# First input projection of a two-block model: three column pairs with seven quarter products, and a slot table for the mixing tasks

## What was changed

The first projection's six token-major groups (two of attention values, two of GLA values, two of r_g) become three pairs with a fourth set of token sums (the sums and differences of token halves and contraction quarters that the seven products need). The order of the groups changes, and the tasks take their slots from a new table. The second block's slot table is changed too. Loads of three small GLA tensors move behind the first two loads of the attention bias, since the sums use their room first.

```diff
+FIRST_MIX = ["aq0", "ak0", "av0 av1", "aq1", "ak1", "rank", "gq0", "gk0", "gv0 gv1", "gr0 gr1"]
+FIRST_AT = {
+    "token_sums": 3, "sums_split": 4, "token_rest": 4, "scores 0": 12, "normalise 0": 13, "probs_turn 0": 15, "scores 1": 15,
+    "weigh 0": 17, "normalise 1": 17, "probs_turn 1": 18.5, "scores 2": 19, "normalise 2": 20, "weigh 1": 20.5,
+    "probs_turn 2": 21.5, "scores 3": 22, "weigh 2": 23, "normalise 3": 23, "probs_turn 3": 25, "weigh 3": 26.5,
+    "scores 4": 26.5, "rank_out": 27, "gate_logits": 28, "normalise 4": 28.5, "probs_turn 4": 30.5, "scores 5": 30.5,
+    "weigh 4": 31, "normalise 5": 31, "probs_turn 5": 32, "scores 6": 32, "normalise 6": 33, "gate_logs": 33, "weigh 5": 33.5,
+    "probs_turn 6": 35, "scores 7": 35, "normalise 7": 36, "weigh 6": 37, "probs_turn 7": 39.5, "gate_sums": 40,
+    "weigh 7": 40.5, "decay": 40.5, "gla_scores": 43.5, "gla_update01": 48.5, "gla_update2": 50.5, "gla_out0": 51.5,
+    "gla_out1": 55, "r_gate 0": 55.5, "r_gate 1": 57.5, "gla_norm": 57.5,
+}
 SECOND_AT = {
-    "token_sums": 1, "sums_split": 2, "token_rest": 2, "rope_in aq0": 3.5, "rope_sum aq0": 3.5, "rope_tables": 4,
+    "token_sums": 1, "rope_tables": 1, "sums_split": 2, "token_rest": 2, "rope_in aq0": 2.5, "rope_sum aq0": 3, "rope aq0": 4,
...
-        for h in range(2):
-            for n, (col, flipped) in enumerate(((qc, True), (kc, True), (vc, False))):
-                g = 3 * h + n
-                whole(w_in1, col + N * h, flipped, 0, g, xt0)
...
-        for n, (col, flipped, dst) in enumerate(g1):
-            whole(w_in1, col, flipped, 0, 7 + n, xt0)
-            then(28 + 4 * n, "evac_flipped" if flipped else "evac", 7 + n, dst)
...
+        xt0p = lambda x: [(turned, 4)] if x in ("g3", "v3") else [(turned, 3)]
...
+        for names in FIRST_MIX:
+            names = names.split()
+            if names == ["rank"]:
+                U_RANK = len(units)
+                unit(w_in1, gc + 2 * GW, RANK, True, 0, 0, DK, G_RANK, True, True)
+            elif len(names) == 2:
+                pair(w_in1, *(first_col[name] for name in names), 0, g, 3, *(first_dst[name] for name in names), xt0p)
+            else:
+                whole(w_in1, first_col[names[0]], True, 0, g, xt0)
+                then(len(units) - 1, "evac_flipped", g, first_dst[names[0]])
+            g += len(names)
+        for task, at in FIRST_AT.items():
...
+            then(at, name, *what)
...
+            dict(act=0, ready=(turned, 2), used=0, quad=view(9216, 2 * KU, T), sums=view(11264, 4, N), k0=2 * KU),
...
-                act.wait_ge(r_done, 4)
+                act.wait_ge(r_done, r_count(d.group))
...
             def ret_scores(h):
                 v.wait_ge(s_full, h + 1)
+                v.wait_ge(ret_tab_in, 48 * (h + 1))
...
-            for part in range(2):
-                pool.dma_start(up_aug[RANK * part:RANK * part + RANK, :], a["w_gla_gate_up"][0]).then_inc(small_in, 16)
-            pool.dma_start(up_aug[2 * RANK:2 * RANK + 1, :], a["b_gla_gate"]).then_inc(small_in, 16)
...
             for p in range(8):
+                if p == 2:
+                    pool.wait_ge(sums_done[3], 4)
+                    for part in range(2):
+                        pool.dma_start(up_aug[RANK * part:RANK * part + RANK, :], a["w_gla_gate_up"][0]).then_inc(small_in, 16)
+                    pool.dma_start(up_aug[2 * RANK:2 * RANK + 1, :], a["b_gla_gate"]).then_inc(small_in, 16)
```

More of the change, by code:

```diff
@@ L310, in build_two_blocks @@
         value_half, cross_read = twice("value_half"), twice("cross_read")
-        sums_done, sums_hi, sums_lo = ([sem(f"{name}{n}") for n in range(3)] for name in ("sums_done", "sums_hi", "sums_lo"))
+        sums_done, sums_hi, sums_lo = ([sem(f"{name}{n}") for n in range(4)] for name in ("sums_done", "sums_hi", "sums_lo"))
         pair_formed, pair_read = sem("pair_formed"), sem("pair_read")
@@ L394, in build_two_blocks @@
         xt0 = lambda q: [(turned, q + 1)]
-        qc, kc, vc = 0, AW, 2 * AW
-        for h in range(2):
-            for n, (col, flipped) in enumerate(((qc, True), (kc, True), (vc, False))):
-                g = 3 * h + n
-                whole(w_in1, col + N * h, flipped, 0, g, xt0)
[L400 to L410, removed]
-        for n, (col, flipped, dst) in enumerate(g1):
-            whole(w_in1, col, flipped, 0, 7 + n, xt0)
-            then(28 + 4 * n, "evac_flipped" if flipped else "evac", 7 + n, dst)
@@ new lines, in build_two_blocks @@
+        gc = 3 * AW + 2 * GKW
+        first_col = dict(aq0=0, aq1=N, ak0=AW, ak1=AW + N, av0=2 * AW, av1=2 * AW + N, gq0=3 * AW, gk0=3 * AW + GKW,
+                         gv0=gc, gv1=gc + N, gr0=gc + GW, gr1=gc + GW + N)
+        first_dst = dict(aq0=att_q[0], aq1=att_q[1], ak0=att_k[0], ak1=att_k[1], av0=att_v[0], av1=att_v[1], gq0=gla_q, gk0=gla_k,
+                         gv0=gla_v[:, :, 0:N], gv1=gla_v[:, :, N:2 * N], gr0=gla_r[:, :, 0:N], gr1=gla_r[:, :, N:2 * N])
+        G_RANK = 6
+        g = 0
@@ L428, in build_two_blocks @@
+        for task, at in FIRST_AT.items():
+            name, *what = task.split()
+            what = [3] if "sums" in name and name != "gate_sums" or name == "token_rest" \
+                else [G_RANK] if name in ("rank_out", "gate_logits") else [int(x) for x in what]
+            then(at, name, *what)
         for slot in after:
@@ L434, in build_two_blocks @@
         W1 = u
-        assert u == 49
         yt0 = lambda q: [(o_done, 4), (o_done, 8), (turned, 5), (turned, 6)][q:q + 1]
@@ L790, in build_two_blocks, with r_count @@
         last_unit.update({(GD1, GD2)[b] + n: (E1, E2)[b] + n for b in range(2) for n in range(NG)})
+        def r_count(g):
+            return 1 if g < 13 else 3 if g < G_W2 else 4
         def full(g):
@@ L1447, in evac @@
                 v.wait_ge(unit_used, full(g))
-                v.wait_ge(r_done, 1 if g < 13 else 3 if g < G_W2 else 4)
+                v.wait_ge(r_done, r_count(g))
                 own.order()
@@ L1691, in token_sums @@
                 v.wait_ge(*d["ready"])
-                v.wait_ge(unit_used, d["used"])
+                if d["used"]:
+                    v.wait_ge(unit_used, d["used"])
                 own.order()
@@ L2267, in scores @@
                 if p < 8:
-                    pe.wait_ge(acc_free, 3 * (p // 4) + 2)
+                    pe.wait_ge(acc_free, 4 * (p // 4) + 2)
                 else:
@@ L2292, in weigh @@
                 if p < 8:
-                    pe.wait_ge(acc_free, 3 * (p // 4) + 3)
+                    pe.wait_ge(acc_free, p // 4 + 3)
                 else:
```

## What the kernel has to compute

```python
h = rms_norm(x, norm_mix_w[i])                 # x: 256 x 2048
proj = h @ w_in[i]                             # w_in: 2048 x 6160
q_a, k_a, v_a, q_g, k_g, v_g, r_g, gate_lr = split_cols(proj, IN_SPLITS)
#      1024 1024 1024  512  512 1024 1024  16
y_a = chunked_band_attention(q_a, k_a, v_a, att_rel_bias[i])
log_a = jax.nn.log_sigmoid(gate_lr @ w_gla_gate_up[i] + b_gla_gate[i]) / 16
o_g = gated_linear_attention(q_g, k_g, v_g, log_a)
y_g = rms_norm(o_g, gla_norm_w[i]) * jax.nn.silu(r_g)
x = x + jnp.concatenate([y_a, y_g], axis=-1) @ w_out[i]
```

## Where the time went without the edit

| what | before |
|---|---|
| three timed runs, median | 2466.21 us |
| the profiled execution, own time | 2466.69 us |
| its span in the trace | 2464.4 us |
| PE busy | 2458.0 us (100%) |
| DVE busy | 1886.7 us (77%) |
| ACT busy | 1279.4 us (52%) |
| chain that ended last, share of PE | 98% |
| granted clock of TensorE, mean | 0.999 |
| DMA, mean | 193 GB/s |

### Its profile

How to read it: one execution, slowest core, us unless ns; L and a number is a source line. 1 busy time by engine, 2 the same in 40 slices (tenths; PEclk the granted TensorE clock), 3 DMA queues, 4 the chain that set the end, 5 groups by cost and what they waited for, 6 DMA issues and landing times.

```text
span 2464.4 us, 30306 instructions
## 1 busy us (share of the span) xinstructions
PE 2458.0 (100%) x11870; PEld 2060.7 (84%) x11870; DVE 1886.7 (77%) x1477; ACT 1279.4 (52%) x1156; POOL 45.5 (2%) x57
## 2 busy tenths in 40 slices
PE   9999999999999999999999999999999999999999
PEld 9988888888888888888888888888888888888887
DVE  5566555899999999986697787657888888888765
ACT  5444445655555555556565455445555555555453
POOL 0000000000000000000000000000000000000000
PEclk9999999999999999999999999999999999999999
DMA  8555455555555565554656465656655555565543
GB/s 282 190 152 176 154 205 188 198 212 205 190 187 197 192 204 196 195 203 152 220 177 220 156 201 175 225 191 214 210 195 194 197 197 195 203 204 199 213 155 120
DMA packets 238428, 476.75 MB, mean 193 GB/s; under 512 B 10022, under 2 KB 11110, under 8 KB 237574
## 3 DMA queue, kind: packets, MB, share of 16 engines
q1 hardware_dynamic: 234678, 460.25, 55.1%
q0 software_dynamic: 3632, 15.28, 1.9%
q10 hardware_dynamic: 32, 0.01, 0.0%
HBM read 471.31 MB, written 4.19 MB: 193 GB/s over the span
## 4 chain that ended last, share of the span: by engine, by line
PE 98%; DVE 1%; issue 0%; ACT 0%; DVEq 0%; ACTq 0%
PE acc L2167 50%; PE acc L2438 7%; PE acc L2440 7%; PE acc L2439 7%; PE acc L2160 6%; PE aux L2438 5%; PE aux L2440 5%; PE aux L2439 5%; PE aux L2225 1%; PE aux L2543 1%; PE aux L2667 0%; PE aux L2307 0%; PE aux L2288 0%; PE acc L2246 0%; PE aux L2388 0%
## 5 line engine op out<-in xcount | busy, mean ns | idle before, releaser
L2167 PE MATMUL acc<-w_hi,act_hi 128*128 128x512 f32 x1836 | 720.2, 392 | 0.1
L2167 PE MATMUL acc<-w_hi,act_lo 128*128 128x512 f32 x1836 | 715.1, 389 | 0.0
L2167 PE MATMUL acc<-w_lo,act_hi 128*128 128x512 f32 x1836 | 714.6, 389 | 0.0
L1303 DVE TENSOR_TENSOR w_lo<-raw,w_hi 128x2048 fp32r<-128x2048 f32 (+1 forms) x199 | 446.3, 2246 | 261.9 <-ACT w_hi L831 261.6
L831 ACT ACTIVATE w_hi<-raw 128x2048 fp32r<-128x2048 f32 (+1 forms) x199 | 374.1, 1880 | 481.0 <-PE acc L2167 388.5
L847 ACT ACTIVATE w_hi<-mem 128x2048 fp32r<-128x2048 f32 x168 | 322.0, 1917 | 256.0 <-PE aux L2440 147.1
L841 ACT ACTIVATE w_hi<-raw 128x2048 fp32r<-128x2048 f32 x140 | 268.3, 1917 | 303.9 <-PE acc L2167 161.1
L1309 DVE TENSOR_TENSOR w_lo<-mem,w_hi 128x2048 fp32r<-128x2048 f32 x168 | 384.1, 2287 | 54.1 <-ACT w_hi L847 53.8
L2167 PEld LDWEIGHTS acc<-w_hi,act_hi 128*128 128x128 f32 x1836 | 344.8, 188 | 72.5 <-issue 2.8
L2167 PEld LDWEIGHTS acc<-w_hi,act_lo 128*128 128x128 f32 x1836 | 344.6, 188 | 72.4
L2167 PEld LDWEIGHTS acc<-w_lo,act_hi 128*128 128x128 f32 x1836 | 344.9, 188 | 70.1
(11 more groups left out here) (211 smaller groups left out, 2165.7 us busy)
## 6 DMA issues: line engine op xcount, KB each, us to landing
raw<-in_w_in SPq DMA_DIRECT2D x103, 1024.0 KB, 5.2
raw<-in_w_ffn_up SPq DMA_DIRECT2D x48, 1024.0 KB, 5.1
mem<-in_w_ffn_down SPq DMA_DIRECT2D x44, 1024.0 KB, 5.2
mem<-in_w_down SPq DMA_DIRECT2D x44, 1024.0 KB, 5.0
mem<-in_w_ffn_up SPq DMA_DIRECT2D x40, 1024.0 KB, 5.1
raw<-in_w_ple_gate SPq DMA_DIRECT2D x32, 1024.0 KB, 5.9
raw<-in_w_gate SPq DMA_DIRECT2D x24, 1024.0 KB, 5.2
raw<-in_w_up SPq DMA_DIRECT2D x24, 1024.0 KB, 5.4
```

Source lines behind the costliest of these rows:

```text
L1303: v.tensor_tensor(w_lo[:, u % SPL, 0:c], raw[:, r, 0:c], w_hi[:, u % SPL, 0:c], ALU.subtract).then_inc(lo_done, 1)
L2167: mm = pe.matmul(acc[:, s, m, 0:width], x[:, k, c], w, start=start and n == 0, stop=stop and n == 2, skip_group_check=True)
```

## Measured

The edit hardly moved the run time (-0.19%).

| what | before | after |
|---|---|---|
| median of 15 timed runs each | 2466.22 us | 2461.55 us (2460.78 to 2462.18) |
| ratio, 95% interval | | 0.9981 [0.9973, 0.9989] |
| the profiled execution, own time | 2466.69 us | 2461.86 us |
| its span in the trace | 2464.4 us | 2459.2 us |
| PE busy | 2458.0 us | 2450.2 us |

The kernel is 4.7 us faster, 0.19%. The forecast was 7.2 us.

The account below looks back on a forecast made before the run. The prediction took TensorE to bound the kernel where the change acts: 8.2 us of matmuls removed, against 1 us of waits and nothing for the second block's slots, gave 2459.0 us, range 2457.3 to 2463.0 us.

Parts of the forecast that it names:

- The work removed: In the first projection's three pairs, 180 matmuls each where 192 stood, 0.227 us per matmul: 8.2 us less for three.
- TensorE sets the end: Where the change acts, TensorE runs without a gap and is the path that sets the end, so the 8.2 us count.
- VectorE keeps up: In the two back-to-back pairs, VectorE's 85 us against 82 us is covered by two or three split tiles in hand.
- the feared way to 2476 us: Per pair, 25.2 us of VectorE under 19.1 us of matmuls; 6.1 us showing in all three pairs loses 18.3 us.
- The price of the slots: Waits of TensorE from the change were put at 1 us, and the second block's new slots at nothing.
- The chances: Whole kernel: faster by over 0.2% 0.82, within 0.2% 0.13, slower by over 0.2% 0.05.

## Review

### Why the prediction was right in its direction and short in one of its terms

**The work removed: right.** The forecast was that each pair does 180 matmuls in place of 192, 36 fewer in all, at 0.227 us, 8.2 us. The traces count 36 fewer. With the three pairs put back to ordinary groups, in the same order and with nearly the same slots, the kernel took 2470.99 us against 2461.55 us with them; 1.7 us of the difference are a wait that only that kernel has, and without this wait its projection products took 8.17 us more.

**TensorE sets the end: right.** What TensorE saved moved the later events by the same amount: the fourth group of transposes, just behind the first projection, starts 6.00 us earlier, and so do all such groups of the next 900 us, by 6.00 to 6.04 us.

**VectorE keeps up: right, by a sum that was too dark.** The forecast set 85 us of VectorE's work against 82 us of TensorE's for the two pairs back to back and let the split tiles in hand cover the excess. VectorE was busy 82.8 us while the two pairs ran, near the forecast, but the 82 us left out the small matmuls that TensorE does between the units: the two pairs took 101.4 us. No matmul of the three pairs waited for a remainder or a difference, so the feared way to 2476 us (VectorE late by 6.1 us in the seven quarter products of each pair) did not occur.

**The price of the slots: wrong, and this is the step that failed.** "I put 1 us of waits against the 8.2, and nothing for the second block's new slots." The tasks' order and slots cost 3.0 us: 2.16 in the first projection and 0.86 in the second. The main cause of the measured 4.7 us is therefore double: 8.2 us of matmuls removed, 3.0 us handed back by where the tasks were put. Another 0.4 us lie outside the span of the trace: runs of the changed kernel take 2.6 to 2.7 us longer than their spans, runs of the kernel before 2.2 to 2.3 us. The forecast had no term for them, and their cause is open. The 3.0 us are made of

- net 0.86 us in the second block: a wait of 1.3 us (from start to start) in its first pair, where an accumulator was read out one and a half slots later than before, behind a split and a partial product on ScalarE, while the rest of that table saves 0.4 us. With the old table for the second block alone the second projection went back from 370.33 to 369.47 us and the time fell to 2460.39 us.
- a wait of 0.58 us in the first projection: the fifth scores task (queries by keys for one pair of heads) stands directly behind the unit that makes its keys, which VectorE takes 1.2 us to copy out of PSUM. With this task half a slot later, behind the next and narrow unit, and the accumulator's copy in the second block back in its old slot both waits vanished and the time fell to 2459.82 us.
- about 1.6 us at junctions, the places where TensorE goes from products to a task or from one task to another, without a wait that the profile shows. Six transposes of the probabilities take 0.57 us from start to start when a product follows, and 0.75 us when the next scores task follows. This happens four times after; before, 0.75 us stands once, ahead of the gate's logits, and nearly every scores task stood behind the weighing, where no such gap shows. With 0.3 us at the tasks of the GLA it makes 0.8 us; the other 0.8 us are longer intervals at the edges of the stretches of products, of which there are 31 in place of 28. The cost stays when the pairs are taken out (2.0 us in the first projection with the new order and slots alone, the 0.6 us wait among it, its own 1.7 us wait and a later start left out), so it belongs to the order and the slots, not to the pairs. No run moved the scores tasks back behind the weighing, so that this would give back the 0.5 us is argued from the traces and not shown, and what inside TensorE makes a junction long is open.

The two views of such a gap, after (a scores task behind the transposes, 85.30 to 86.05 us):

```profile
85.30 0.82 PE L2297 MATMUL aux<-ident,mem 128*128 128x128 f32 x6
86.05 0.50 PE L2288 MATMUL aux<-mem 64*128 64x128 f32 x4
```

and before (a product behind them, 99.69 to 100.26 us):

```profile
99.69 0.81 PE L2288 MATMUL aux<-ident,mem 128*128 128x128 f32 x6
100.26 0.36 PE L2160 MATMUL acc<-act_hi,w_hi 128*128 128x256 f32 x1
```

**The chances.** The time lies within the stated range of 2457.3 to 2463.0 us. The measured ratio of 0.9981 lies a hair short of a gain of 0.2%, to which 0.82 was given. With a gain forecast at 0.29%, costs of 3.5 us where 1 was set were enough to miss it. Two tables with about a hundred entries had changed, and the near absence of waits in the old kernel says nothing of the waits that a new table makes.

### What to carry to other kernels

When one engine sets the end and nearly never waits, count its instructions: with the order of the tasks held, matmuls removed times their start-to-start interval came true here to 0.1 us. Then price each moved task by itself: what does the next instruction of that engine need from it, and what stands ahead of it in the queue of the engine that provides it? A read-out that frees an accumulator belongs directly behind the last product of its group, and a task that needs a fresh evacuation belongs one unit later. One task moved by one and a half slots cost 1.2 of the 8.2 us that 36 matmuls brought.

### What the runs showed of the hardware

- Products of 512 columns start every 0.227 us at a granted clock of 1.00 (the 2.4 GHz level). In the kernel without pairs whose last weighing ran ahead of its transposes TensorE waited 4.7 us, and behind that they started every 0.427 us at 0.50 (the 1.2 GHz level). The Trainium skill, "TensorE: Matmul & The Clock Gate", section "Wait — 56ns, not 53.3ns?", gives 426.7 ns at the low clock and 215.7 ns at the full one from start to start. The run agrees at the low clock, and at the full clock these rounded float32 products are 11 ns slower than the page; the measurement decides. With the page's figure 36 matmuls would be an estimated 7.8 us.
- That wait cost more than its length: the six transposes behind it took 1.16 us in place of 0.57, and the next 48 products 1.9 us more than usual. Behind the waits of 1.3, 0.6 and 1.7 us in the other kernels the granted clock was 1.00, and the products started at their usual intervals.
- What follows a small matmul can have a price without a wait: six transposes with a scores task behind them took 0.18 us more than with a product behind them (0.75 against 0.57 us, in all four cases after the change), while the weighing took the same with either. The first product of 512 columns behind a task took about 0.1 us more than the others (0.31 to 0.34 us to the second one's start in place of 0.227).
- Part of the time lies outside the span of the trace and differs from program to program, steadily: 2.6 to 2.7 us in the 23 runs of the changed kernel and of the one with two tasks moved, 2.2 to 2.3 us in all runs of the four others. What decides it is open.
